# Order of the first feed-forward products and of the loads between its two matrix products, in a one-core transformer kernel

## The diff under test

It has two parts.

**Order of products.** The order in which products are taken is now a list, `FIRST`, and `PLACE` gives a product's number in it. It begins (0,0), (0,1), (1,0), (1,1), then (0,2) to (0,6), then (1,2) to (1,6), and from group 2 on it is as before. All counts in waits that were computed from `PRODUCTS * c + p` are now taken from `PLACE`. (0, 1) now goes to pair2 (`apart`), and (1, 1) to pair1. ScalarE's and VectorE's work follows the new list, still two products ahead; s3 is split in one piece of 2048 columns where it was two (384 and 128 columns of four blocks each), its lower part after the weights of (1, 1). The two operations that sum s4 stand in the iteration of (0, 2) where they stood in that of (0, 3). SyncE loads group 1's blocks in the order B11, B21, B12, B22, where it was B12, B22, B11, B21.

**Order of loads between the two matrix products.** `load_second(1)` and `load_hidden(3)` now stand ahead of `load_residual(0)`, `load_hidden(4)` ahead of `load_residual(1)`, and `load_second(2)` and `load_second(3)` move down to the units 8 and 10.

```diff
+    FIRST = [(c, p) for p in range(2) for c in range(2)]
+    FIRST = sorted(FIRST) + [(c, p) for c in range(2) for p in range(2, PRODUCTS)]
+    FIRST += [(c, p) for c in range(2, NC) for p in range(PRODUCTS)]
+    PLACE = {key: n for n, key in enumerate(FIRST)}
+
+    def apart(c):
+
+        return pair1 if c else pair2
...
         for c in range(END):
-            for blk in ((B12, B22, B11, B21) if c == 0 else (B11, B12, B21, B22)):
+            for blk in ((B11, B21, B12, B22) if c == 0 else (B11, B12, B21, B22)):
                 load_first(sp, c + 1, blk)
...
         for n in range(3):
             load_hidden(sp, n)
-        sp.wait_ge(f_mm, 14 * END + 2)
-        load_residual(sp, 0)
         store_square(sp, END, A11)
-        sp.wait_ge(f_mm, 14 * END + 4)
-        load_residual(sp, 1)
         load_second(sp, 1)
         load_hidden(sp, 3)
-        for form in (A22, S3, A12):
+        load_residual(sp, 0)
+        for form in (A22, S3):
             store_square(sp, END, form)
-        load_second(sp, 2)
-        load_second(sp, 3)
-        for n in range(4, len(UNITS) + 2):
+        load_hidden(sp, 4)
+        load_residual(sp, 1)
+        load_hidden(sp, 5)
+        store_square(sp, END, A12)
+        for n in range(6, len(UNITS) + 2):
             load_hidden(sp, n)
-            for c in range(4, NC):
-                if n == AT[6, c - 4] + 3:
+            for c in range(2, NC):
+                if n == (AT[6, c - 4] + 3 if c >= 4 else 4 + 2 * c):
                     load_second(sp, c)
...
     def w_upper(act, c, p):
-        n = PRODUCTS * c + p
+        n = PLACE[c, p]
...
+        for n, (c, p) in enumerate(FIRST):
+            if n == 0:
+                for j in range(2):
+                    snap(act, 0, 0, j)
+                w_upper(act, *FIRST[2])
+                x_upper(act, NT - 1)
+                continue
+            if n + 2 < len(FIRST):
+                w_upper(act, *FIRST[n + 2])
...
+            if n == 1:
+                act.wait_ge(wc.xs_done, 7)
+                act.activation(xf.s3[0][:, :, :], xf.s3_sum[:, :, :], ACT.Copy).then_inc(sh_done, 1)
+                sum_upper(act, NT // 2 - 1)
+                act.wait_ge(wc.xs_done, 8)
+                act.activation(gathered(xf.s2[0]), xf.s2_sum[:, :, :, :], ACT.Copy).then_inc(sh_done, 1)
+            if c == 1 and p == 2:
+                for j in range(2):
+                    snap(act, 1, 0, j)
...
         if c:
-            pool.wait_ge(wl_done, PRODUCTS * (c - 1) + 5)
+            pool.wait_ge(wl_done, PLACE[c - 1, 4] + 1)
...
+            if n == 1:
+                split(dve, xf.s3[1][:, :, :], xf.s3_sum[:, :, :], xf.s3[0][:, :, :], 1)
+                sum_lower(dve, NT // 2 - 1)
+                add_square(dve, 0, 1)
+                split(dve, gathered(xf.s2[1]), xf.s2_sum[:, :, :, :], gathered(xf.s2[0]), 2)
+            if (c, p) == (1, 2):
+                last_hidden(dve, 0)
+                add_square(dve, 1, 1)
...
+            if c == 0 and p == 5:
+                split(dve, xf.s4[1][:, :, :], xf.s4_sum[:, :, :], xf.s4[0][:, :, :], 3)
...
-            n = PRODUCTS * c + p
+            n = PLACE[c, p]
...
-            if c == 0 and p == 1:
-                pe.wait_ge(wc.y_done, NT - 1)
-            if c == 0 and p == 2:
-                pe.wait_ge(wc.y_done, NT)
+            if c < 2 and p == 1:
+                pe.wait_ge(wc.y_done, NT - c)
+            if c == 1 and p == 0:
+                pe.wait_ge(wc.xv_done, 19)
...
+                elif c == 0 and p == 2:
+                    pe.wait_ge(add_done, j + 1)
+                elif p == 2 or c > 1 and p == 1:
                     pe.wait_ge(add_done, 6 * (c - 1) + {1: 0, 2: 4}[p] + j + 1)
...
-        for c in range(NC):
-            for p in range(PRODUCTS):
-                inner(c, p)
+        for c, p in FIRST:
+            inner(c, p)
```

More of the change, by code:

```diff
@@ L3689, in snap @@
         blk = {0: A11, 3: S3, 4: A22, 6: A12}[p]
[L3690 removed]
+        act.wait_ge(f_mm, 2 * PLACE[c, p] + j + 1)
         if c and j == 0:
@@ L3706, in scalar @@
     def scalar(act):
[L3707 to L3710, removed]
-        for c in range(NC):
-            for p in range(PRODUCTS):
[L3713 to L3727, removed]
-                    second_upper(act, ahead - PRODUCTS * NC)
-                if p in (0, 3, 4, 6):
-                    for j in range(2):
-                        snap(act, c, p, j)
-                if c == 0 and p == 4:
-                    act.wait_ge(s4_done, 2)
-                    act.activation(xf.s4[0][:, :, :], xf.s4_sum[:, :, :], ACT.Copy).then_inc(sh_done, 1)
@@ new lines, in scalar @@
+        for n, (c, p) in enumerate(FIRST):
[7 more added lines that the diff above has]
+                w_upper(act, *FIRST[n + 2])
+            else:
+                second_upper(act, n + 2 - len(FIRST))
+            if n == 1:
[7 more added lines that the diff above has]
+                    snap(act, 1, 0, j)
+            if p in (3, 4, 6) or p == 0 and c > 1:
+                for j in range(2):
+                    snap(act, c, p, j)
+            if c == 0 and p == 4:
+                act.wait_ge(s4_done, 2)
+                act.activation(xf.s4[0][:, :, :], xf.s4_sum[:, :, :], ACT.Copy).then_inc(sh_done, 1)
@@ L3848, in add_square @@
     def add_square(dve, c, p):
-        form, of, at, snapped = {1: (A11, pair1, 1, 0), 4: (A22, pair2, 2, 4), 5: (S3, pair2, 5, 2)}[p]
+        form, of, at, snapped = {1: (A11, apart(c), 1, 0), 4: (A22, pair2, 2, 4), 5: (S3, pair2, 5, 2)}[p]
         dst = formed[form]
@@ L3916, in vector @@
     def vector(dve):
[L3917 removed]
         w_lower(dve, 0, 1)
         scale_x(dve, NT - 1)
[L3920 to L3921 removed]
+        w_lower(dve, *FIRST[2])
         x_lower(dve, NT - 1)
[L3923 to L3951 removed]
@@ new lines, in vector @@
+        for n, (c, p) in enumerate(FIRST):
+            if n == 0:
+                continue
+            if n + 2 < len(FIRST):
+                w_lower(dve, *FIRST[n + 2])
+            else:
+                for side in range(2):
+                    second_lower(dve, n + 2 - len(FIRST), side)
+            if n == 1:
[6 more added lines that the diff above has]
+                add_square(dve, 1, 1)
+            if c > 1 and p == 0:
+                last_hidden(dve, c - 1)
+            if p in (4, 5) or c > 1 and p == 1:
+                add_square(dve, c, p)
+            if p == 6 and c < END:
+                sum_hidden(dve, c)
+            if n == 4:
+                dve.wait_ge(wc.xs_done, 8)
+                dve.tensor_tensor(gathered(xf.s4_sum), gathered(xf.a12[0]).bitcast(F32), xf.s2_sum[:, :, :, :],
+                                  ALU.subtract).then_inc(s4_done, 1)
+                dve.wait_ge(s4_done, 1)
+                dve.tensor_tensor(xf.s4_sum[:, :, :], xf.s4_sum[:, :, :], xf.a12[1][:, :, :].bitcast(F32),
+                                  ALU.add).then_inc(s4_done, 1)
+            if c == 0 and p == 5:
+                split(dve, xf.s4[1][:, :, :], xf.s4_sum[:, :, :], xf.s4[0][:, :, :], 3)
@@ L3992, in inner @@
         def inner(c, p):
-            n = PRODUCTS * c + p
+            n = PLACE[c, p]
             upper, lower = ring[n % 3]
             xh, xl = X_FACTORS[p]
-            to = chain(c) if chained(p) else (pair1 if p == 1 else pair2)
+            to = chain(c) if chained(p) else (apart(c) if p == 1 else pair2)
             pe.wait_ge(wl_done, n + 1)
@@ L4014, in inner @@
                     pe.wait_ge(snap_done, 8 * (c - 2) + 6 + j + 1)
-                elif c and p:
+                elif c == 0 and p == 2:
+                    pe.wait_ge(add_done, j + 1)
+                elif p == 2 or c > 1 and p == 1:
                     pe.wait_ge(add_done, 6 * (c - 1) + {1: 0, 2: 4}[p] + j + 1)
```

44 lines of the change are left out of this document (5 added, 39 removed).

## The program it belongs to

```python
def sqrelu_mlp(h, w1, w2):
    return jnp.square(jax.nn.relu(h @ w1)) @ w2

...
        x = x + sqrelu_mlp(rms_norm(x, norm_ffn), w1, w2)
    return rms_norm(x, final_norm)
```

## The kernel as it stood

| | |
|---|---|
| median of 3 runs | 2488.6 us (2486.84 to 2488.91) |
| the profiled execution | 2489.19 us, of which its span is 2487.3 us |
| PE busy | 2442.1 us, 98% of the span |
| PEld, DVE, ACT, POOL busy | 82%, 58%, 40%, 26% |
| granted TensorE clock, mean | 0.995 of full speed |

### Its profile

The page is one execution under the profiler, slowest core; times in us unless marked ns, Lnnn a source line. Parts: engine busy times, 40 slices in busy tenths (PEclk is TensorE's granted clock), DMA queues, the critical chain, the costliest instruction groups (busy, mean ns, idle before and its releaser), DMA issues.

```text
span 2487.3 us, 34307 instructions
## 1 busy us (share of the span) xinstructions
PE 2442.1 (98%) x12016; PEld 2052.0 (82%) x12016; DVE 1446.1 (58%) x2625; ACT 986.4 (40%) x1862; POOL 656.2 (26%) x1005
## 2 busy tenths in 40 slices
PE   8999999999999999999999999999998999999998
PEld 7888888888888988888878888888876888778887
DVE  4563544635522530377765778677476766777785
ACT  5443433433412432555543544444242333333332
POOL 3453433534100210622201001001132323333111
PEclk9999999999999999999999999999999999999999
DMA  6220211202522322122244101112432434743432
GB/s 217 73 87 21 84 48 44 81 21 75 203 95 100 116 66 89 37 62 61 74 148 149 61 28 51 62 52 68 142 110 102 178 127 153 298 176 131 165 101 78
DMA packets 93680, 250.71 MB, mean 101 GB/s; under 512 B 10208, under 2 KB 31072, under 8 KB 92768
## 3 DMA queue, kind: packets, MB, share of 16 engines
q1 hardware_dynamic: 93536, 248.79, 29.4%
HBM read 180.59 MB, written 63.96 MB: 98 GB/s over the span
## 4 chain that ended last, share of the span: by engine, by line
PE 89%; DVE 4%; DMA 3%; issue 2%; ACT 1%; SPq 1%; POOL 0%; DVEq 0%; POOLq 0%; ACTq 0%
PE ra_qkv_ps L1252 14%; PE ff_ps L4019 11%; PE ff_ps L4046 10%; PE gl_vr_ps L2683 7%; PE ra_gate_ps L1252 7%; PE wa_y_ps L372 6%; PE wb_y_ps L3016 4%; PE la_x_ps L1485 4%; PE wc_y_ps L3397 3%; PE gl_j_ps L2642 3%; PE ff_ps L4072 2%; PE la_cq_ps L1407 1%; PE la_kv_ps L1407 1%; PE at_T_ps L1974 1%; PE gl_l_ps L2709 1%
## 5 line engine op out<-in xcount | busy, mean ns | idle before, releaser
L4046 PE MATMUL ff_ps<-ff_p,ff_p 128*128 128x512 f32 x1176 | 269.9, 391 | 5.7 <-DVE ff_even L3909 2.8
L4046 PEld LDWEIGHTS ff_ps<-ff_p,ff_p 128*128 128x128 f32 x1176 | 221.4, 189 | 54.0 <-issue 7.3
L1037 DVE TENSOR_TENSOR ra_sT<-ra_s_ps,ra_decay 128x128 f32<-128x128 f32 x64 | 18.7, 291 | 187.9 <-PE ra_s_ps L1291 187.9
L3666 ACT ACTIVATE ff_p<-ff_h 128x1024 fp32r<-128x1024 f32 x51 | 54.1, 1062 | 169.0 <-PE ff_ps L4046 153.3
L1252 PE MATMUL ra_qkv_ps<-ra_wide_h,ra_xl 128*128 128x512 f32 x256 | 104.1, 406 | 8.5 <-DVE ra_wide_l L982 8.2
L880 POOL TENSOR_TENSOR ra_rot<-ra_qk,ra_cos 128x128 f32<-128x128 f32 x64 | 32.3, 505 | 293.2 <-ACT ra_qk L672 293.2
L4019 PE MATMUL ff_ps<-xf_s_upper,ff_w_lower 128*128 128x512 f32 x256 | 101.7, 397 | 6.2 <-issue 4.4
L3893 DVE TENSOR_TENSOR ff_p<-ff_h,ff_p 128x1024 fp32r<-128x1024 f32 x51 | 79.4, 1556 | 47.4 <-ACT ff_p L3666 47.4
L2410 POOL TENSOR_SCALAR gl_mo<-gl_so 128x1 f32<-128x1 f32 x32 | 16.4, 513 | 332.8 <-ACT gl_osq L2348 332.8
L1252 PE MATMUL ra_qkv_ps<-ra_narrow_h,ra_xl 128*128 128x512 f32 x256 | 103.7, 405 | 0.0
L372 PE MATMUL wa_y_ps<-wa_wh,wa_gl 128*128 128x512 f32 x256 | 102.3, 400 | 0.8 <-DVE ra_vl L1057 0.6
(11 more groups left out here) (525 smaller groups left out, 7331.9 us busy)
## 6 DMA issues: line engine op xcount, KB each, us to landing
ff_h<-hidden SPq DMA_DIRECT2D x53, 512.0 KB, 3.4
hidden<-ff_s SPq DMA_DIRECT2D x29, 512.0 KB, 2.8
ff_v<-in_w_ff SPq DMA_DIRECT2D x28, 512.0 KB, 7.7
ra_raw<-in_w_wide_a SPq DMA_DIRECT2D x24, 512.0 KB, 3.8
ff_b<-in_w_ff SPq DMA_DIRECT2D x24, 512.0 KB, 6.0
hidden<-ff_a SPq DMA_DIRECT2D x24, 512.0 KB, 2.7
ra_raw<-in_w_narrow_a SPq DMA_DIRECT2D x16, 512.0 KB, 3.8
staging<-in_w_vr_c SPq DMA_DIRECT2D x16, 512.0 KB, 4.6
```

The source lines that it names most:

```text
L3666: act.activation(slots[n % 3][0][:, :, :], h_raw[n % 4][:, :, :], ACT.Copy).then_inc(ph_done, 1)
L4046: end = pe.matmul(to[:, u, :], a[:, k, i * P:(i + 1) * P], b[:, k, :], start=(opens and p < 3 and k == 0 and m == 0), stop=(k == 1 and m = ...
```

## Expected

PE, busy 98% of the span, bounds the kernel; its waits and low clock lose 24.3 us, the most to gain. Product order 5.3 plus loads 6.8 give 12.1 us less: median 2488.6 becomes 2476.5 us, range 2471 to 2483.

## Measured

Run time went down by 0.55%.

The changed kernel takes 2474.6 us (median of 5 runs, 2473.43 to 2476.57), beside 2488.6 us for the kernel before (5 runs, 2486.84 to 2489.8): 14.0 us less, a ratio of 0.9945 with a 95% interval of 0.9934 to 0.9956. The forecast was 2476.5 us, that is 12.1 less. The profiled execution took 2474.6 us with a span of 2472.8 us, 14.5 less than the span before.

The account below looks back on a forecast made before the run.

Parts of the forecast that it names:

- clock behind it: First matrix product: TensorE at the lower clock after a wait, 1.7 us behind (0, 2), 2.8 behind (0, 6).
- A wait of (0, 2) appears: First matrix product: (0, 2) waits 2.0 to 2.8 us, taken as 2.6, for VectorE's queue with GpSimd's turns.
- The second wait goes: First matrix product: (0, 5) no longer waits; 4.7 + 1.7 us vanish, margin 1.3 us, 0 without a clock drop.
- The third stays: First matrix product: (0, 6) still waits for s4's lower part, 4.4 us plus 0.3, with 2.8 of clock: 7.5.
- The 0.3 for the adds that stand together: First matrix product, wait before (0, 6): 0.3 us added because both adds stand together behind a weight part.
- Part 2: Loads for the second matrix product come earlier; of 7.2 us lost, 0.3 to 0.5 stay: 6.8 less.
- Rival (b): Second matrix product: turns slip by one, unit 0 or 1 waits 1.4 us, clock costs 1.7: 2479.6 us, chance 0.17.
- the margin at unit 0: Start of second matrix product: VectorE finishes unit 0's lower parts at 2158.8, PE wants them at 2159.8; margin 1.0 us.
- SyncE's queue as a danger (d): First matrix product: SyncE's in-order queue holds group 1, B21 landing about 27 us after issue: slower, 2494 us, chance 0.04.
- rival (c): First matrix product: wait of (0, 2) leaves the clock alone or is hidden by early B21; 2472.2 us, chance 0.12.

Follow-up runs that it names:

- again: The changed kernel measured and profiled once more with nothing edited, against the changed kernel's first measurement: 2474.89 us.

## Afterwards

### Why the prediction was right

By its own terms, in us, from the profiled executions:

| | before | forecast | after | again |
|---|---|---|---|---|
| wait of (0, 2), forecast 2.0 to 2.8 | (of (0, 3)) 1.8 | 2.6 | 2.3 | 2.2 |
| clock behind it | 1.7 | 1.7 | 0 | 1.7 |
| (0, 5), wait and clock | 6.4 | 0 | 0 | 0 |
| wait of (0, 6) | 4.4 | 4.7 | 4.4 | 4.4 |
| clock behind it | 2.8 | 2.8 | 2.7 | 1.7 |
| wait of (1, 5) | 0 | 0 | 0.3 | 0 |
| second matrix product, without the 0.3 us that all three traces have | 7.2 | 0.4 | 0.1 | 0.1 |
| sum | 24.3 | 12.2 | 9.8 | 10.1 |

24.3 - 9.8 = 14.5, as between the two spans: these rows hold the whole gain.

- **A wait of (0, 2) appears**: right, in place, size (2.3) and cause. VectorE's queue took 15.0 us from the weight part of (1, 1), at 1846.16, to the end of that of (0, 2), where the forecast had 14.5 to 15.3. That GpSimd's turns make it was shown by holding back one GpSimd operation, which ended the wait.
- **The second wait goes**: right. The margin was as thin as stated (1.3 us, and 0 without the drop of the clock): in the first trace, with no drop, the add ended at 1877.36 and (0, 5) began at 1877.70. Two edits that brought TensorE there 2 us sooner each gave back 1.8 us, and in one of them 1.7 more to the clock.
- **The third stays**: right, 4.4 us, with the s4 split as its cause (moving it ended the wait). The 0.3 for the adds that stand together was not seen.
- **Part 2**: right. The loads alone gave 7.6 us, the forecast 6.8. Rival (b) did not come: no wait stood at units 0 and 1. But the margin at unit 0, stated as 1.0 us, was used up: TensorE waited 0.1 us there, and 0.2 with GpSimd's difference held back. That a late hidden form costs was shown by putting eight blocks back in front; it also showed a path that the prediction does not have, from the sixth form through VectorE's order to the eviction that opens unit 4. No run moves chunk 1 alone.
- **SyncE's queue as a danger (d)**: group 1's blocks were in time; with the old load order B11 was not, at a price of 4.5 us. The landing 27 us after its issue that (d) needed came in no run.
- **What was mis-sized**: the clock. The forecast charged 1.7 behind the first wait and 2.8 behind the third. The first trace had 0 and 2.7, the second 1.7 and 1.7. The sum of the two was 2.7 and 3.4, not 4.5. That is 1.8 and 1.1 us less, the largest part of what the sums lie below the forecast's (12.2 - 9.8 = 2.4 and 12.2 - 10.1 = 2.1); rival (c) came half true in one of two executions. The rest is in 0.3 for the second matrix product, the 0.3 for the adds and the 0.3 or 0.4 by which the wait of (0, 2) was shorter, less the 0.3 at (1, 5) in the first trace. No large errors cancel here: all but that at (1, 5) lie on the same side.

### What to carry to other kernels

When VectorE and GpSimd both read two operands from SBUF, count their queues as one: add the other engine's operations as turns, and check a wait put down to VectorE by holding back GpSimd first. When a wait near a thin margin is removed, name what the engine runs into next: here two different edits each took away a 2.3 us wait and won at most 1 us (one run each). In an in-order transfer queue, ask of every bulk load which small load stands behind it; eight blocks ahead of two 0.5 MB forms cost 10.3 us, most of it through the second of them. Follow such a load to the last thing that waits behind its consumer, here an eviction.
